# Weight casts of a hybrid encoder step: the size of their rows, and when they are issued

**Profile.** The page is one execution under the profiler, slowest core; times in us unless marked ns, Lnnn a source line. Parts: engine busy times, 40 slices in busy tenths (PEclk is TensorE's granted clock), DMA queues, the critical chain, the costliest instruction groups (busy, mean ns, idle before and its releaser), DMA issues.

```text
span 3296.5 us, 54285 instructions; the slowest of 8 cores (3278.2 to 3296.5 us)
## 1 busy us (share of the span) xinstructions
PE 2700.4 (82%) x13804; PEld 1243.1 (38%) x13804; DVE 1975.2 (60%) x3203; ACT 2167.3 (66%) x3204; POOL 675.8 (20%) x1303
## 2 busy tenths in 40 slices
PE   1455278889898989898999999999998899995675
PEld 1222133434433434344444444444443344442332
DVE  1356378975796588547865586456653356513892
ACT  1245266766775778578777888688976778862441
POOL 2122123322231123012211122021210112100331
PEclk9878689999999999999999999999999999997898
DMA  9478855558846775678458955776567776675556
GB/s 152 93 149 148 124 148 150 151 160 229 223 147 183 220 213 150 185 220 219 143 169 219 257 150 165 213 226 182 152 168 174 216 177 158 169 213 176 153 160 211
DMA packets 372249, 586.47 MB, mean 178 GB/s; under 512 B 117280, under 2 KB 141664, under 8 KB 371088
## 3 DMA queue, kind: packets, MB, share of 16 engines
q1 hardware_dynamic: 361232, 554.06, 60.4%
q0 software_dynamic: 10720, 28.94, 6.9%
HBM read 546.69 MB, written 86.59 MB: 192 GB/s over the span
## 4 chain that ended last, share of the span: by engine, by line
PE 55%; DMA 11%; ACT 9%; issue 9%; DVE 8%; another core or an unknown queue 3%; POOL 2%; SPq 2%; DVEq 0%; ACTq 0%; POOLq 0%
PE PSA L1815 13%; PE PSA L1834 8%; PE PSA L1612 6%; PE PSA L1613 5%; PE PSA L1545 5%; PE PSA L1546 5%; ACT PT L1556 3%; PE PSA L1460 3%; DMA WF<-wout_s 2%; PE PSA L1793 2%; DMA XT<-xp 2%; PE PSA L962 1%; DMA WF<-wdn_s 1%; DMA y<-XM 1%
## 5 line engine op out<-in xcount | busy, mean ns | idle before, releaser
L1556 ACT ACTIVATE PT<-PSA 128x1024 bf16<-128x1024 f32 (+2 forms) x1152 | 1103.7, 990 | 336.8 <-PE PSA L1546 300.6
L1815 PE MATMUL PSA<-XN2T,WF 128*128 128x512 bf16 x2816 | 677.4, 387 | 42.4 <-ACT RA L2132 23.4
L1612 PE MATMUL PSA<-PT,VS 128*128 128x512 bf16 (+1 forms) x1152 | 434.1, 378 | 96.1 <-ACT PT L1556 78.2
L1545 PE MATMUL PSA<-QT,KX 128*128 128x512 bf16 (+1 forms) x1152 | 434.0, 378 | 43.9 <-ACT PT L1556 39.1
L1546 PE MATMUL PSA<-QT,KX 128*128 128x512 bf16 (+2 forms) x1152 | 429.0, 373 | 0.0
L1613 PE MATMUL PSA<-PT,VS 128*128 128x512 bf16 (+2 forms) x1152 | 427.0, 372 | 0.0
L1815 PEld LDWEIGHTS PSA<-XN2T,WF 128*128 128x128 bf16 x2816 | 273.8, 99 | 391.0 <-issue 93.3
L1903 POOL TENSOR_TENSOR ACB<-ACB,ACA 128x512 f32<-128x512 f32 x176 | 247.5, 1406 | 675.8 <-DVE ACB L1880 675.7
L1834 PE MATMUL PSA<-WF,HT 128*128 128x512 bf16 x1408 | 342.6, 382 | 39.1 <-DMA WF<-wdn_s 34.5
L1612 PEld LDWEIGHTS PSA<-PT,VS 128*128 128x128 bf16 x1152 | 112.8, 98 | 290.2 <-issue 205.3
L1834 PEld LDWEIGHTS PSA<-WF,HT 128*128 128x128 bf16 x1408 | 135.9, 98 | 206.9 <-issue 58.3
(11 more groups left out here) (288 smaller groups left out, 4132.9 us busy)
## 6 DMA issues: line engine op xcount, KB each, us to landing
WF<-wup_s SPq DMA_DIRECT2D x352, 256.0 KB, 2.9
WF<-wdn_s SPq DMA_DIRECT2D x352, 256.0 KB, 4.3
VS<-vs_s SPq DMA_DIRECT2D x288, 256.0 KB, 4.4
KX<-kn_s SPq DMA_DIRECT2D x288, 128.0 KB, 3.8
KX<-kr_s SPq DMA_DIRECT2D x288, 128.0 KB, 4.0
XT<-xp SPq DMA_DIRECT2D x64, 512.0 KB, 7.0
WF<-wout_s SPq DMA_DIRECT2D x128, 256.0 KB, 7.5
WR<-wrgx_s SPq DMA_DIRECT2D x68, 256.0 KB, 6.0
```

Source lines behind the costliest of these rows:

```text
L1545: q.e.matmul(PSP[p][:, 0:n0], KX[i % 3][:, tt * 128:(tt + 1) * 128], QT[:, h, l0:512], start=True, stop=True)
L1556: q.e.activation(out=PT[m % 3][:, 0:n0 + n1], in_=PSP[banks.of("s", k, h, u)][:, 0:n0 + n1], func=AF.Exp, scale=SCALE).then_inc(*A_act.mar ...
L1612: q.e.matmul(PS[a][:, l0:512], VS[i % 3][:, tt, :], PT[m % 3][:, 0:n0], start=u == 0, stop=False)
L1815: i = q.e.matmul(PS[p], WF[w % 5][:, c * 128:(c + 1) * 128], XN2T[:, c, :], start=c == 0, stop=c == 7)
```

**Starting point.**

- median of 3 runs: 3292.41 us (3288.11 to 3644.07)
- profiled execution, its own time: 3297.51 us
- span of its slowest core (core 7): 3296.5 us
- spans of the 8 cores: 3278.2 to 3296.5 us
- mean granted TensorE clock of the cores: 0.932 to 0.946
- TensorE matmul busy: 2700.4 us, 82%
- ScalarE, VectorE, GpSimd busy: 66%, 60%, 20%
- q1 (SP): data moved, share of 16 engines: 554.06 MB, 60.4%
- q0 (POOL, casts): 28.94 MB, 6.9%

**Task.**

```
xn   = rmsnorm(x, norm_mix_g)
proj = xn @ w_in              # 384 query latent | 256 kv latent | 32 rotary key | 512 rg_x | 512 rg_gate
o_mla = latent attention over all earlier chunks of 64 tokens (8 heads x 64)
rg_x  -> causal conv width 4 -> RG-LRU scan;  o_rg = h * gelu(rg_gate)
x = x + concat(o_mla, o_rg) @ w_out               # w_out 1024 x 1024
up = rmsnorm(x, norm_ffn_g) @ w_ffn_up            # 1024 x 5632
x = x + (gelu(conv3(up)[:2816]) * conv3(up)[2816:]) @ w_ffn_down   # 2816 x 1024
y = rmsnorm(x, final_norm_g)
```

**Modification.** What C_gp issues is cut and reordered: W_IN in 8 transfers (one per k), W_UQX in 3, w_rgx in 4 with two of them ahead of W_UQX, w_rgg in 4, each after the square of input tile 0 to 3. The load of GFIN waits for the square of tile 8. W_gp becomes one list of 74 casts of 256 KB as written: 8 of w_out, 44 of w_up (half a pair each), 22 of w_dn, each exactly what one WF load will read. Four of them are issued after the square of each input tile, from tile 2 to tile 20, and from the 17th on each also waits for the cast 16 places back. Readers wait for their own tile of the weight.

```diff
     def C_gp(q):
-        q.e.dma_start(out=IDB[:], in_=ident_d).then_inc(*L_id.mark())
-        q.e.dma_start(out=W_IN[:], in_=w_in_d).then_inc(*L_win.mark())
...
+        q.e.dma_start(out=IDB[:], in_=ident_d).then_inc(*L_id.mark())
+        for k in range(8):
+            q.e.dma_start(out=W_IN[:, k, :], in_=w_in_d[:, k, :]).then_inc(*L_win.mark(k))
...
-        q.e.dma_start(out=W_UQX[:], in_=w_uqx_d).then_inc(*L_wq.mark())
+        for c in range(2):
+            q.e.dma_start(out=wrgx_s[:, c], in_=w_rgx_d[:, c]).then_inc(*L_rgx.mark(c))
+        for k in range(3):
+            q.e.dma_start(out=W_UQX[:, k, :, :], in_=w_uqx_d[:, k, :, :]).then_inc(*L_wq.mark(k))
...
-        q.e.dma_start(out=wrgx_s, in_=w_rgx_d).then_inc(*L_rgx.mark())
-        q.e.dma_start(out=wrgg_s, in_=w_rgg_d).then_inc(*L_rgg.mark())
+        for c in range(2, 4):
+            q.e.dma_start(out=wrgx_s[:, c], in_=w_rgx_d[:, c]).then_inc(*L_rgx.mark(c))
...
+        for c in range(4):
+            q.wait_ge(*X_act.at("sq", c))
+            q.e.dma_start(out=wrgg_s[:, c], in_=w_rgg_d[:, c]).then_inc(*L_rgg.mark(c))
+            yield -1.0
...
+    CASTS = ([("o", n_, c_) for n_ in range(2) for c_ in range(4)] +
+             [("u", j_, s_) for j_ in range(NPAIR) for s_ in range(2)] +
+             [("d", n_, c_) for n_ in range(2) for c_ in range(11)])
+
+    def w_tile(kind, a, c, out, up, down):
+        if kind == "u":
+            return up[a, c].rearrange("p k n -> p (k n)")
+        return (out if kind == "o" else down)[a, :, 2 * c:2 * c + 2, :].rearrange("p a n -> p (a n)")
+
     def W_gp(q):
...
+        for i, x in enumerate(CASTS):
+            t = 2 + i // 4
+            q.wait_ge(*X_act.at("sq", t))
+            if i >= 16:
+                q.wait_ge(*L_cast.at(*CASTS[i - 16]))
+            q.e.dma_start(out=w_tile(*x, wout_s, wup_s, wdn_s), in_=w_tile(*x, w_out_d, w_up_d, w_dn_d)
+                          ).then_inc(*L_cast.mark(*x))
+            yield at_p(t // 4, (t % 4) * 0.1)
...
     def F_sp(q):
...
+            y = (kind,) + x[-2:]
+            q.wait_ge(*L_cast.at(*y))
+            q.e.dma_start(out=WF[i % 5][:], in_=w_tile(*y, wout_s, wup_s, wdn_s)).then_inc(*L_wf.mark(i))
```

More of the change, by code:

```diff
@@ L458, in build_program @@
         sig("L_" + n, 1) for n in ("id", "win", "wq", "ukt", "wk", "wv", "wra", "wri")]
-    L_rgx, L_rgg = sig("L_rgx", 1), sig("L_rgg", 1)
-    L_wout, L_wup, L_wdn = sig("L_wout", 2), sig("L_wup", 4), sig("L_wdn", 2)
+    L_rgx, L_rgg, L_cast = sig("L_rgx", 4), sig("L_rgg", 4), sig("L_cast", 16)
     L_xt, L_tabk, L_tabt, L_wr = sig("L_xt", 2), sig("L_tabk", 1), sig("L_tabt", 1), sig("L_wr", 3)
@@ L499, in C_sp @@
         yield -9.0
+        q.wait_ge(*X_act.at("sq", 8))
         q.e.dma_start(out=GFIN[:], in_=gfin_d).then_inc(*L_gfin.mark())
-        yield -0.9
+        yield 0.0
     def C_gp(q):
-        q.e.dma_start(out=IDB[:], in_=ident_d).then_inc(*L_id.mark())
-        q.e.dma_start(out=W_IN[:], in_=w_in_d).then_inc(*L_win.mark())
         q.e.memset(CON[:, 0:1], 0.25)
@@ L565, in C_vec @@
         yield -9.0
-    def W_gp(q):
[L568 to L581, removed]
+    CASTS = ([("o", n_, c_) for n_ in range(2) for c_ in range(4)] +
[5 more added lines that the diff above has]
+        return (out if kind == "o" else down)[a, :, 2 * c:2 * c + 2, :].rearrange("p a n -> p (a n)")
+    def W_gp(q):
+        for i, x in enumerate(CASTS):
[6 more added lines that the diff above has]
+            yield at_p(t // 4, (t % 4) * 0.1)
     def X_sp(q):
@@ L953, in K_mm @@
     def K_mm(q):
-        q.wait_ge(*L_win.at())
+        q.wait_ge(*L_win.at(7))
         for b in range(NBLK):
@@ L1153, in Q_mm @@
     def Q_mm(q):
-        q.wait_ge(*L_wq.at())
+        q.wait_ge(*L_wq.at(2))
         for k in range(NOWN):
@@ L1230, in R_sp @@
             if kind == "x":
-                q.wait_ge(*L_rgx.at())
+                q.wait_ge(*L_rgx.at(c))
                 q.e.dma_start(out=WR[i % 3][:], in_=wrgx_s[:, c]).then_inc(*L_wr.mark(i))
             else:
-                q.wait_ge(*L_rgg.at())
+                q.wait_ge(*L_rgg.at(c))
                 q.e.dma_start(out=WR[i % 3][:], in_=wrgg_s[:, c]).then_inc(*L_wr.mark(i))
@@ L2091, in E_sp @@
                 q.wait_ge(*R_pe.at("w", w - 3))
[L2092 to L2097, removed]
+            src = w_tile(*x, wout_s, wup_s, wdn_s)
             q.e.dma_start(out=WR[w % 3][:].rearrange("p a n -> p (a n)"), in_=src).then_inc(*L_wr.mark(w))
```

**Effect.** Run time went down by 1.7%.

The changed kernel takes 3236.8 us (median of four runs, 3230.84 to 3374.43) against 3290.26 us (3287.61 to 3644.07) for the kernel before. The ratio is 0.9831 with a 95% interval of 0.9803 to 0.9859: 1.7% faster, well clear of nothing and just short of the 2% that was called "faster". Some executions are disturbed (the cores of one die show a lower clock and take longer); they are in the medians given here but left out of all ratios, so a run with too few others has its times but no ratio. The profiled execution took 3231.79 us (span 3230.8, core 4; the eight cores 3202.2 to 3230.8). The forecast was 3215 within 3168 to 3268: the time lies in the range, and 53 to 56 us of the 78 are there (53 by the medians, 56 by the ratio).

A forecast was written before the change was run, and what follows sets the result against it. TensorE bounds the body, transfers the opening. 47 − 6 + 0 + 38 − 6 + 5 = 78 us off 3297.5 gives 3219.5, or 3214 on the median's footing, stated as 3215; likely 3185 to 3248, stretched to 3168 to 3268.

The forecast's parts named there:

- What bounds the kernel: Whole kernel: the body is bound by TensorE, which the change leaves alone, and the opening (0 to 412 us) by transfers.
- First stretch, +47: Up to ACT's 101.3 us: two rounds of loads at 14 us each, tile done by 54 us; gain 47 us (40 to 56).
- 107 to 157 us, −6: Eight half up casts land in this idle stretch and hold up single rows: 0 to 15 us lost, taken as 6.
- 157 to 343 us, 0: Same up-cast bytes in 32 halves; finer records could return 20 us, bursts take as much; taken as 0.
- 343 to 414 us, +38: The 55.3 us pckv wait becomes some 12 us: gain 43, less 5 for the last ten down casts (30 to 48).
- Nothing later can swallow it: After the opening: gains stay, since the body runs a fixed order on a TensorE busy over 0.86.
- POOL, −6: 63 more transfers issued on POOL at 0.52 us, 33 us, delaying kv-row norms: 0 to 33 us lost, taken as 6.
- Clock, +5: From 107 us to the body: fewer holes let matmuls run nearer the upper clock; 0 to 20 us, taken as 5.
- The mechanism: Long merged cast records hold each engine 3.7 us; eight rows each behind one make 30 us, the XT waits' size.
- Given back in bursts: Rival: bursts of sixteen half casts hold q0 30 us and expose stores; gain only 29 us, 3263; chance 0.27.
- Nothing for row size: Rival: out and down casts stay in long records, only the dealing acts; 3264; chance 0.04.
- A rule against it: Counter-rule: transfers of 1 MiB or more; fixed 2.0 us each as engine time adds 126 us, about 3340.

The follow-up runs named there:

- rows_only: The kernel before, its transfers and places kept, with a pitch in the scratch weights so all large casts go in 4 KB rows; ratio 0.9956.
- old_casts: all_lump with the constants and rg casts also back in their old transfers, leaving the changed kernel's instruction order on the engines; ratio 0.9882.
- down_early: The changed kernel with all 22 down casts issued at tiles 15 to 17, in place of four a tile up to tile 20; ratio 0.9813.
- down_lump: The changed kernel, orders kept, with only the 22 down casts put back into the two old 2.8 MB transfers at tile 15; ratio 0.9875.
- pairs: merged with two neighbouring tiles per cast, 37 casts for 74; 3222.14 us, no ratio.
- merged: The changed kernel with rg, out and down weights stored tile by tile in input and scratch, so their casts merge into long records; ratio 0.9762.
- all_lump: The changed kernel, other instruction orders kept, with out, up and down casts in the old transfers at about the old places; ratio 0.9893, 3262.07 us.
- rg_first: merged with the first rg cast issued ahead of the eight W_IN casts, engine orders the same; ratio 0.9756.
- scratch_tiles: The changed kernel with only the scratch of rg, out and down weights laid out tile by tile, inputs unchanged; 3222.57 and 3232.79 us, no ratio.

**Why the prediction was right and wrong.**

- **What bounds the kernel.** Right: the opening gave nearly all, the body next to nothing. The lead is 56 us at tile 26 and 61 at tile 63.
- **First stretch, +47.** 40.9 measured at tile 5, the lower end of 40 to 56. Two waits of 15.0 and 14.8 us, forecast at 14 each. The rounds were sized rightly. The difference is the start: SP's 20.1 us at the w_rgx cast held XT 2 and 3 back, and tile 2 came 3.2 us later than before instead of earlier. I had read POOL's queue and VectorE's releases for this stretch and not SP's order, which the planner made anew.
- **107 to 157 us, −6.** The lead went from 40.9 to 37.3 at tile 9: −4. The number holds, its base doesn't. In rows_only, where the old order stood, the same stretch took 30 us of the 45.7. The lead most likely survived in the changed kernel because its order has this path shorter by 26 us (old_casts, 6.6 to 32.4).
- **157 to 343 us, 0.** +6 at tile 15 (37.3 to 42.9), within ±20.
- **343 to 414 us, +38.** The step that failed. By tile 18 it was +37 (42.9 to 79.9), by tile 26 24 of it were gone. The term held 5 us for the last ten down casts; they cost about 20 (down_early). Net 13 (14 by the eight cores); dealing the down casts alone gives 11 to 20 (down_lump). "Nothing later can swallow it" was the sentence that hid it: from 420 to 440 us the DMA engines are still full, and the casts dealt past my last stretch were billed at 5 us.
- **POOL, −6.** No wait of POOL for L_cast is in the trace. What the issues cost isn't shown: pairs, with 37 fewer, leads merged by 3 to 6 us on the slowest core and trails it by 1 on the median of eight.
- **Clock, +5.** The granted clock of 107 to 157 us is 0.82 for 0.73 and of 343 to 414 0.84 for 0.59, but 0.72 for 1.00 in the first 107. No run separates what that was worth.
- **The mechanism.** Short rows do shorten single waits, and the changed kernel's two XT waits came out about 1 us from the 14 forecast. But the working behind it failed: halved records left the XT wait at 37.8 us in merged, for 15 by the sum. Nor does record length explain the time: rows_only gained 0.4% and merged, with long records, is the faster kernel. Of the 56 us at tile 26, some 34 came with the new order (old_casts), −3 with the cut of constants and w_rgx (all_lump), +15 with dealing out and up, +11 with dealing down. The eight cores say 34, 0, 9 and 20 of 63.5, and the ratios 39, −4, 6 and 14 of 56: over half for the order in each. The largest part I never named: that new waits make another plan, and another plan another kernel.
- **The rivals.** "Given back in bursts" had its object partly right: kn_s waits of 13.6 and 18.2 us are in the chain, below the 25 us named as its sign. "Nothing for row size" (3264) is near what all_lump measures, 3262.07, though that run undoes the dealing of the large casts too, and what it keeps is mostly the order. The 126 us of "A rule against it" are an estimate from the fixed 2.0 us per transfer in the Trainium skill (DMA: Bandwidth & Descriptors, Anatomy of one DMA — SWDGE (gpsimd) path), as if that were engine time. Nothing of that size is there: with 63 more transfers the kernel is 1.7% faster. The Trainium skill's rule of 1 MiB or more (DMA: Bandwidth & Descriptors, Rules for kernel authors) isn't borne out on the way there: pairs, with casts of 512 KB for 256 KB as written, is level with merged. No run went to 1 MiB and above with the deal kept.

The forecast of 3215 was so 17 to 22 us too low, and what the last ten down casts cost beyond the 5 us billed (15 to 19 us) is of that size. That the sum came this near is partly luck: the order's gift stood in for what the row size was to bring.

The best kernels here are merged and rg_first, at 0.976.

**What to carry to other kernels.**

While a queue of DMA work is the bound, moving or cutting transfers can merely move a wait from one tile to the next, as in rows_only, rg_first and down_early. So follow a gain at least to the last transfer of the batch before booking it. Where a planner fixes each engine's order, list the order anew after any edit to a wait, and run the new order with the old work: here that kept over half of the gain. And a forecast for a wait should name the next wait in line, with its size.

**What the runs showed of the hardware.**

- A cast from memory to memory without gaps went out in few long records: 16 of 16 KB written for a 256 KB cast (merged) and 16 of 32 KB for a 512 KB one (pairs). It isn't always 16: the two old down casts of 2.8 MB make 288 of the 352 packets of the earlier trace rows, 144 each, or 128 records of 22 KB and the 16 at the end. Up casts in 4 KB rows made 5616 packets where the changed kernel had 2024, for 6% more engine time.
- In 4 KB rows casts moved 108 GB/s, in long records 124 in the same stretch.
- WR loads from w_rgx's scratch landed in a median of 4.1 to 4.4 us where the scratch was laid out by tiles (scratch_tiles, merged) or with a gap behind each row (rows_only), and in 5.0 (changed) and 6.0 us (before) where its rows were 8 KB apart. The rows read are 2 KB in each case.
- A stall late in the opening swallowed a lead whole: 32 us won at tile 5 by one cast moved forward (rg_first against merged) were 2.7 us a tile later, behind a kn_s store of 38.3 us, where the median landing before was 3.4 us.
